# Reordered start of a streaming encoder layer, and v projected transposed

**Profile.** The page is one execution under the profiler, slowest core; times in us unless marked ns, Lnnn a source line. Parts: engine busy times, 40 slices in busy tenths (PEclk is TensorE's granted clock), DMA queues, the critical chain, the costliest instruction groups (busy, mean ns, idle before and its releaser), DMA issues.

```text
span 1923.1 us, 23013 instructions
## 1 busy us (share of the span) xinstructions
PE 1658.4 (86%) x7569; PEld 1283.7 (67%) x7570; DVE 1323.8 (69%) x1780; ACT 798.0 (41%) x1374; POOL 376.5 (20%) x331
## 2 busy tenths in 40 slices
PE   1793799989998999889279999999999999999950
PEld 1682577568855885554168888888888887788840
DVE  3488978986779677533769754775474788474937
ACT  2323333422242321231067653564353677364736
POOL 3213002300330000000122321122121213122228
PEclk9996889998998899779589999999999999999975
DMA  6873325223421434112449795879585999678966
GB/s 199 268 250 142 120 89 196 101 107 107 154 102 69 150 121 153 66 44 77 153 141 367 258 310 176 282 246 306 174 282 161 365 371 375 191 260 285 363 192 263
DMA packets 145867, 386.46 MB, mean 201 GB/s; under 512 B 17486, under 2 KB 27887, under 8 KB 138638
## 3 DMA queue, kind: packets, MB, share of 16 engines
q1 hardware_dynamic: 131662, 334.31, 47.7%
q0 software_dynamic: 14144, 51.39, 11.2%
HBM read 312.27 MB, written 73.40 MB: 201 GB/s over the span
## 4 chain that ended last, share of the span: by engine, by line
PE 67%; DVE 16%; DMA 7%; issue 4%; POOL 4%; ACT 3%; SPq 1%; DVEq 0%; ACTq 0%; POOLq 0%
PE bank L736 13%; PE bank L1164 8%; PE bank L1166 8%; PE bank L1165 8%; DVE big L1696 7%; PE bank L807 6%; DMA arena<-in_w_dram 6%; PE bank L1179 4%; PE bank L1181 4%; PE bank L1180 4%; PE bank L1145 2%; PE bank L761 2%; PE bank L822 1%; PE bank L828 1%; POOL rf L709 1%
## 5 line engine op out<-in xcount | busy, mean ns | idle before, releaser
L1696 DVE SCALAR_TENSOR_TENSOR big<-big,cols 128x512 f32<-128x512 f32 x480 | 350.6, 789 | 3.1
L2137 DVE TENSOR_TENSOR rest<-arena,high 128x1024 fp32r<-128x1024 f32 x256 | 300.4, 1221 | 52.3 <-ACT high L1537 52.1
L1164 PE MATMUL bank<-high,xeh 128*128 128x512 f32 x768 | 305.9, 398 | 16.1 <-DVE xel L2129 16.1
L1166 PE MATMUL bank<-high,xel 128*128 128x512 f32 x768 | 301.1, 392 | 0.0
L1165 PE MATMUL bank<-rest,xeh 128*128 128x512 f32 x768 | 300.5, 391 | 0.0
L1537 ACT CAST high<-arena 128x1024 fp32r<-128x1024 f32 x256 | 253.5, 1052 | 76.9 <-DVE big L2116 38.0
L736 PE MATMUL bank<-xTh,ring 128*128 128x512 f32 x832 | 273.7, 405 | 5.1 <-DVE xTl L1641 5.1
L807 PE MATMUL bank<-arena,big 128*128 128x512 f32 x512 | 230.9, 605 | 1.6 <-ACT big L1312 1.6
L736 PEld LDWEIGHTS bank<-xTh,ring 128*128 128x128 f32 x832 | 162.0, 195 | 45.5 <-DVE xTl L1641 5.8
L1164 PEld LDWEIGHTS bank<-high,xeh 128*128 128x128 f32 x768 | 145.4, 189 | 46.9 <-issue 18.1
L807 PEld LDWEIGHTS bank<-arena,big 128*128 128x128 f32 x512 | 96.9, 194 | 115.6 <-issue 113.8
(11 more groups left out here) (207 smaller groups left out, 2376.9 us busy)
## 6 DMA issues: line engine op xcount, KB each, us to landing
arena<-in_w_dram SPq DMA_DIRECT2D x96, 2048.0 KB, 14.8
ring<-wi_d SPq DMA_DIRECT2D x42, 1024.0 KB, 4.9
wi_d<-ring SPq DMA_DIRECT2D x14, 1024.0 KB, 5.9
big<-in_x_dram SPq DMA_DIRECT2D x16, 512.0 KB, 4.9
res_d<-big SPq DMA_DIRECT2D x16, 512.0 KB, 3.1
arena<-res_d SPq DMA_DIRECT2D x16, 512.0 KB, 5.6
x_d<-arena SPq DMA_DIRECT2D x16, 512.0 KB, 2.7
sum_d<-arena SPq DMA_DIRECT2D x16, 512.0 KB, 3.6
```

Source lines behind the costliest of these rows:

```text
L1164: pe.matmul(dst[:, :], xeh[:, k, :], wh13[s][w][:, k, :], start=(k == 0), stop=False)
L1166: m = pe.matmul(dst[:, :], xel[:, k, :], wh13[s][w][:, k, :], start=False, stop=(k == KD - 1))
L1696: m = dve.scalar_tensor_tensor(mix[c % 2][:, ct, :], u[:, ct, k:k + T], w, mix[c % 2][:, ct, :], ALU.mult, ALU.add)
L2137: dve.tensor_tensor(wl[s][w][:, k2, :], we[s][w][:, k2, :], f32(wh13[s][w][:, k2, :]), ALU.subtract)\
```

**Timings so far.**

| | before |
|---|---|
| median of 3 runs | 1924.71 us (1922.03 to 1924.83) |
| profiled execution, its own time | 1925.0 us |
| span of its trace | 1923.1 us |
| PE busy | 1658.4 us (86%) |
| DVE (VectorE) busy | 1323.8 us (69%) |
| ACT (ScalarE) busy | 798.0 us (41%) |
| DMA, mean rate over the span | 201 GB/s |

**Reference program.**

```python
x = layer_norm(x, ln_in_g, ln_in_b)
proj = x @ w_in[l] + b_in[l]                    # 1024 -> 1792 columns
a, gt = proj[..., :c1], proj[..., c1:c2]        # 512 + 512: conv value and gate
q, k, v = proj[..., c2:c3], proj[..., c3:c4], proj[..., c4:]   # 512 + 128 + 128
conv_out = conformer_conv(a, gt, w_dw[l], ln_conv_g[l], ln_conv_b[l])   # width 31, causal
attn_out = swa_gqa_sinks(q, k, v, sinks[l])     # 8 heads, window of 128
mix = jnp.concatenate([conv_out, attn_out], axis=-1) @ w_out[l] + b_out[l]
x = layer_norm(ALPHA * x + mix, ln_mix_g[l], ln_mix_b[l])
ffn = hier_moe(x, ...)                          # 32 experts, 2 for each token
x = layer_norm(ALPHA * x + ffn, ln_ffn_g[l], ln_ffn_b[l])
```

**Modification.**

- The small loads are split in two groups. The column vectors, the depthwise weights and the sinks (`ROWS`) go first, then the first four weight tiles and the tokens of chunk 0, then the vectors broadcast over all partitions and the router's weights (`SMALL`). The fold of ALPHA into the broadcast vectors moves from the head of VectorE's program to behind six weight tiles.
- The four token tiles of chunk 0 have memory of their own, and each has two PSUM banks of its own for its transposes. Tiles are normalised ahead of the evacuation of earlier ones.
- SyncE stores a weight tile after it has issued the next load, and stores the residual of chunk 0 later.
- v is projected as the other tiles are (channels on partitions), copied by ScalarE, and transposed by TensorE, in chunks 1 to 3 behind the first half of the output projection.
- In chunk 0 the bias of v is added after 56 taps, not 64, and the taps around it are dealt out anew.
- The loads of the last stage count on 8 semaphores, not on 16.

```diff
+        XB0 = (TP, bank[2:4], bank[4:6], bank[6:8])
+        def x_tile(c, j):
+            return rt[:, j - 2, :] if c == 0 and j >= 2 else xt[:, j % 2, :]
+        def x_banks(c, j):
+            return XB0[j] if c == 0 else TP
...
             load_x(0, 0)
             load_x(0, 1)
-            for t, src in SMALL:
-                sp.dma_start(t, src, allow_slow_non_contiguous=True).then_inc(S["ld_small"], 16)
+            for t, src in ROWS:
+                sp.dma_start(t, src, allow_slow_non_contiguous=True).then_inc(S["ld_rows"], 16)
...
-            for n in range(NRAW):
-                load_raw(n)
-            load_x(0, 2)
-            store_res(0, 0)
-            store_tile(0)
-            load_raw(NRAW)
-            store_res(0, 1)
-            load_x(0, 3)
-            for n in range(1, NW):
-                store_tile(n)
+            load_raw(0)
+            load_x0(2)
+            load_raw(1)
+            load_x0(3)
+            load_raw(2)
+            load_raw(3)
+            for t, src in SMALL:
+                sp.dma_start(t, src, allow_slow_non_contiguous=True).then_inc(S["ld_small"], 16)
+            for n in range(NW):
                 if n + NRAW < NW:
                     load_raw(n + NRAW)
-                if n == 3:
-                    store_res(0, 2)
-                    store_res(0, 3)
-                if n == 5:
+                store_tile(n)
+                if 4 <= n < 4 + TT:
+                    store_res(0, n - 4)
+                if n == 8:
                     load_x(1, 0)
                     load_x(1, 1)
...
             def v_tile(c):
                 pe.wait_ge(S["qk_ready"], 5 * c + 2)
-                w = tile(c, NW - 1)
+                project(c, PR[1][:, :], NW - 1).then_inc(S["v_done"], 1)
+
+            def v_transposes(c):
+                pe.wait_ge(S["vT_ready"], c + 1)
                 for j in range(TT):
-                    cols_j = slice(j * P, (j + 1) * P)
-                    for k in range(KD):
-                        for i, (a, b_) in enumerate(((xTh, k), (xTh, KD + k), (xTl, k))):
-                            m = pe.matmul(PR[1][:, cols_j], a[:, k, cols_j], w[:, b_, :],
-                                          start=(k == 0 and i == 0), stop=(k == KD - 1 and i == 2))
-                m.then_inc(S["v_done"], 1)
+                    m = pe.transpose(PR[2][:, j * P:(j + 1) * P], pT[:, j, :], ident[:, :])
+                m.then_inc(S["vtr_done"], 1)
...
                 out_half(c - 1, 0)
+                v_transposes(c)
                 scores(c, 0)
...
             def vT_evac(c):
                 act.wait_ge(S["v_done"], c + 1)
                 act.copy(pT[:, :, :], PR[1][:, :].rearrange("p (j n) -> p j n", j=TT)).then_inc(S["vT_ready"], 1)
...
-            dve.wait_ge(S["c_halo"], 2)
-            ln1(0, 0)
-            ln1(0, 1)
-            for j in range(TT):
-                if j >= 2:
-                    ln1(0, j)
-                tile_rest(j)
-                xT_rest(0, j)
+            dve.wait_ge(S["c_halo"], 2)
+            ln1(0, 0)
+            ln1(0, 1)
+            xT_rest(0, 0)
+            tile_rest(0)
+            ln1(0, 2)
+            xT_rest(0, 1)
+            tile_rest(1)
+            ln1(0, 3)
+            xT_rest(0, 2)
+            tile_rest(2)
+            xT_rest(0, 3)
+            tile_rest(3)
...
-            conv_taps(0, 50, 64)
+            conv_taps(0, 50, 56)
             v_evac(0)
```

More of the change, by code:

```diff
@@ L273, in build @@
         HT = OB
+        XB0 = (TP, bank[2:4], bank[4:6], bank[6:8])
+        def x_banks(c, j):
+            return XB0[j] if c == 0 else TP
         S = {n: sem(n) for n in (
-            "passed", "c_ident", "c_tri", "c_ones", "c_fold", "c_halo", "c_vhalo", "cols_tr", "cols_in",
+            "passed", "c_ident", "c_tri", "c_ones", "c_fold", "c_halo", "c_vhalo", "cols_tr", "cols_in", "ld_rows",
             "ld_small", "w_hi", "w_rest", "xt_gain", "xh_ready", "ld_wout", "ln1_st", "ln1_var", "ln1_rs",
@@ L280, in build @@
             "var_done", "cv_sum", "cv_ready", "cpw_ready", "dg_ready", "bc_done", "crs_ready", "un_ready",
-            "mixc_ready", "q_done", "qk_ready", "v_done", "v_ready", "s_done", "sm_st", "sm_neg", "p_ready",
+            "mixc_ready", "q_done", "qk_ready", "v_done", "vT_ready", "vtr_done", "v_ready", "s_done", "sm_st", "sm_neg", "p_ready",
             "es_ready", "pn_ready", "ptr_done", "pT_ready", "pv_done", "o_ready", "halo_kv", "o_done",
@@ L292, in build @@
         x_in = [sem(f"x_in{i}") for i in range(2)]
+        x0_in = [sem(f"x0_in{i}") for i in range(2)]
         r_in = [sem(f"r_in{i}") for i in range(NRT)]
@@ L297, in build @@
         w2_in = [sem(f"w2_in{i}") for i in range(2)]
-        f_in = [sem(f"f_in{i}") for i in range(NT)]
+        f_in = [sem(f"f_in{i}") for i in range(NT // 2)]
         def at(t, i):
@@ L347, in build @@
         ]
+        ROWS = []
         at_row = 0
@@ L350, in build @@
             n = vec.shape[0] // P
-            SMALL.append((vrow[at_row:at_row + n, :], vec.rearrange("(k p) -> k p", p=P)))
+            ROWS.append((vrow[at_row:at_row + n, :], vec.rearrange("(k p) -> k p", p=P)))
             at_row += n
-        SMALL.append((vrow[at_row:at_row + GQ, :].rearrange("g (a d) -> g a d", a=NKV),
-                      b_in0[Q0:K0].rearrange("(a g d) -> g a d", a=NKV, g=GQ)))
-        SMALL.append((wrow, w_dw0))
+        ROWS.append((vrow[at_row:at_row + GQ, :].rearrange("g (a d) -> g a d", a=NKV),
+                     b_in0[Q0:K0].rearrange("(a g d) -> g a d", a=NKV, g=GQ)))
+        ROWS.append((wrow, w_dw0))
         for g in range(2):
-            SMALL.append((sink_b[g * AC:(g + 1) * AC, :],
+            ROWS.append((sink_b[g * AC:(g + 1) * AC, :],
                           sinks[0].rearrange("(a c g) -> a g c", a=1, g=2)[:, g, :].broadcast_to([AC, GQ])))
-        NSMALL = len(SMALL)
+        NSMALL, NROWS = len(SMALL), len(ROWS)
         block = ctx.enter_context(nc.Block())
@@ L372, in load_x, with load_x0 @@
                 sp.dma_start(xt[:, j % 2, :], x_d[n]).then_inc(x_in[j % 2], 16)
+            def load_x0(j):
+                sp.dma_start(x_tile(0, j), x_d[j]).then_inc(x0_in[j - 2], 16)
             def store_res(c, j):
@@ L380, in load_res @@
                 n = 4 * c + j
-                sp.wait_ge(S["xb_out"], 16 * (n + 1))
+                sp.wait_ge(S["xb_out"], 16 * max(n + 1, TT))
                 if n >= NRT:
@@ L546, in _ @@
             for t in range(NT):
-                sp.dma_start(fin[:, t, :], sum_t[t]).then_inc(f_in[t], 16)
+                if t >= NT // 2:
+                    sp.wait_ge(f_in[t - NT // 2], 16)
+                sp.dma_start(fin[:, t, :], sum_t[t]).then_inc(f_in[t % (NT // 2)], 16)
             for t in range(NT):
@@ L573, in _ @@
                       allow_small_or_imprecise_dtypes=True).then_inc(S["c_tri"], 1)
-            pool.wait_ge(S["ld_small"], 16 * NSMALL)
-            pool.wait_ge(S["c_fold"], 2)
             def rstd(var_sem, rs_sem, n, k):
@@ L586, in residual @@
                     pool.wait_ge(S["xb_out"], 16 * n)
-                pool.tensor_tensor(xb[:, :], xt[:, j % 2, :], ag_b[:, :], ALU.mult).then_inc(S["xb_st"], 1)
+                pool.tensor_tensor(xb[:, :], x_tile(c, j), ag_b[:, :], ALU.mult).then_inc(S["xb_st"], 1)
                 pool.wait_ge(S["xb_st"], n + 1)
@@ L603, in _ @@
                 ln1_rstd(0, j)
+            pool.wait_ge(S["c_fold"], 2)
+            for j in range(TT):
                 residual(0, j)
@@ L717, in x_transposes @@
                     for k in range(4):
-                        m = pe.transpose(TP[h][:, k * P:(k + 1) * P],
-                                         xt[:, j % 2, (4 * h + k) * P:(4 * h + k + 1) * P], ident[:, :])
+                        m = pe.transpose(x_banks(c, j)[h][:, k * P:(k + 1) * P],
+                                         x_tile(c, j)[:, (4 * h + k) * P:(4 * h + k + 1) * P], ident[:, :])
                     m.then_inc(S["xtr_done"], 1)
@@ L916, in middle_period @@
                 x_transposes(c + 1, 0)
-                pe.wait_ge(S["v_ready"], c + 1)
                 out_half(c - 1, 1)
@@ L923, in middle_period @@
                 scores(c, 1)
+                pe.wait_ge(S["v_ready"], c + 1)
                 out_half(c - 1, 2)
@@ L1004, in last_period @@
                 out_half(c - 1, 0)
+                v_transposes(c)
                 scores(c, 0)
+                out_half(c - 1, 1)
                 pe.wait_ge(S["v_ready"], c + 1)
-                out_half(c - 1, 1)
                 out_half(c - 1, 2)
@@ L1095, in _ @@
             pe.wait_ge(S["c_ones"], 3)
-            pe.wait_ge(S["ld_small"], 16 * NSMALL)
+            pe.wait_ge(S["ld_rows"], 16 * NROWS)
             pe.transpose(OB[:, 0:NV], vrow, ident[0:NV, 0:NV])
@@ L1102, in _ @@
             for j in range(TT):
-                if j:
-                    pe.wait_ge(S["xT_ready"], 2 * j)
+                if j == TT - 1:
```

(69 more changed lines are left out.)

**Effect.** New time over old: 0.9846, so faster.

| | before | after |
|---|---|---|
| median | 1924.54 us (1922.03 to 1924.83, 4 runs) | 1892.74 us (1889.64 to 1901.91, 4 runs) |
| span of the profiled execution | 1923.1 us | 1887.9 us |

The ratio is 0.9846, with a 95% interval of 0.9811 to 0.9880: the kernel is 31.8 us faster. The profiled execution of after is the fastest of its four. Run again, beside further runs of before, it took 1893.15 us (1891.84 to 1893.5, 5 runs) against 1924.18, with a ratio of 0.9834 (0.9821 to 0.9848).

What follows compares the result with a forecast made beforehand. The prediction took the start to be bound by loads and ScalarE's tile loop, then projections by TensorE's pace, with VectorE's taps ending the first chunk. Gains 27 - 1 + 2 + 13 = 41 us gave 1884 us, range 1871 to 1902.

Steps and rivals of the forecast that it cites:

- The first projection starts 27 us sooner: Start, chunk 0: small loads split, tiles with own banks; projections start near 35 us, not 62.12, 27 us sooner.
- The projections then run at TensorE's pace, and VectorE's taps move with them: Chunk 0's projections: ten tiles take 56.22 us as before, and VectorE's taps, ending the first chunk, come equally sooner.
- DMA costs 1 us; at worst it starves the start: Start: DMA engines, 89% busy in 70 to 120 us, must move the same bytes in less time; 1 us off the gain.
- the counter-argument: Start: DMA starvation, residual stores and weight tiles held back in turn, start gain lost; about 1932 us, slower given 0.02.
- The bias of v ahead of eight taps gives 2 us: Chunk 0, VectorE nearly full: adding v's bias ahead of eight taps gives some 2 us; all taps still needed.
- v gives 4.7 us in each of chunks 1 to 3, 13 in all: v's projection: 5.47 us plus transposes (half of 0.88), not 10.67; 4.7 us per chunk, 14 in all, 13 counted.

**Why the prediction was right in its direction and 9 us too low.**

I predicted 1884 us with a range of 1871 to 1902, as 27 us from an earlier first projection, less 1 for DMA, plus 2 from the earlier bias of v, plus 13 from the shorter projection of v. Measured were 1892.7 us. The main cause of the gain is twofold, and each half was measured by itself: the new start without the new v took 1910.5 us, 15.0 less than before; the new v without the new start 1910.4 us, 15.1 less. I had counted 28 us for the start and 13 for v. The start brought about half of its share and v somewhat more than its own, so part of the total's closeness is luck.

- **The first projection starts 27 us sooner.** It starts 24.5 us sooner (62.12 to 37.58 us). The mechanism was right: the last small load that the start waits for ended at 13.1 and not at 23.7 us, and with memory and banks of their own for each token tile ScalarE's idle time for the next transposes fell from 4.26 us a tile to 0.57 or less. No kernel took these two apart; by the traces they are 10.6 and 13.9 us. The step was sized a little high: ScalarE began at 15.8 us, not 14, four tiles took 21.0, and VectorE's last low part another 0.7.
- **The projections then run at TensorE's pace, and VectorE's taps move with them.** This step failed, and it is the one that cost the sum. From the first projection to the cast of the last weight tile it took 56.8 us before and 66.8 after, so 10 of the 24.5 us were gone again. The fold of ALPHA moved behind six weight tiles, and with it GpSimd's residual of the first chunk: eight operations of 2.3 to 3.3 us each, which before were done at 70 us, ahead of the first tap at 82.6, now run beside the taps. A tap beside one takes 2.8 to 2.9 us and not 0.75. The first tap and the three groups of taps that meet them took 24.8 us, and 10.2 us once the residual was cut to 16 of 1024 columns. With that cut the last weight tile came 8.9 us sooner, the bias of v in chunk 1 8.3 and the experts' first matmul 7.9, which is most of the 9 to 10 that are missing. (That kernel's total, 1918.4 us, says nothing on this: other residuals made the router fill 50 blocks of tokens and not 48.)
- **The stretched taps cost time because VectorE had become the bound.** With all residuals kept but their stores moved so that SyncE no longer waited 28 us for GpSimd between the weight tiles, the last weight tile was cast at 95.7 and not at 104.4 us, and still chunk 0's taps ended at 216.7 us, as in after (216.6). That kernel as a whole took 1900.6 us, some 8 more than after, all of it lost behind this point; the cause of that is open. With three of the four residuals computed ahead of the taps, the stretch from first projection to the end of the taps fell from 180.3 to 170.0 us. 4.4 us of that were paid back as a later first projection, and the kernel took 1888.5 us beside 1893.2, two times whose intervals overlap.
- **DMA costs 1 us; at worst it starves the start.** It did not. With the residual cut to 16 columns the DMA share in 80 to 90 us rose from 0.86 to 1.03 and TensorE stayed full. The residual stores did hold back weight tiles, as the counter-argument had it (SyncE waited 28.1 us for GpSimd), but as the moved stores show, those tiles were not what chunk 0 ended on. I had named the stores as a way to hold loads up and not asked what the residual's arithmetic would run beside.
- **The bias of v ahead of eight taps gives 2 us.** Between the last weight tile and the end of the taps 3.1 us were gained, of this size. I ran no kernel that isolates it.
- **v gives 4.7 us in each of chunks 1 to 3, 13 in all.** The price of the projection was right: five tiles, v among them, take 27.44 us, so 5.49 each, where v took 10.67 before. The sum for v was about right too (15.1 us alone by the medians, 8.5 to 16.2 by the interval of the ratio, 12.4 at the experts' first matmul), but not the split. In chunk 1 v was worth about 1 us: the chain of waits had TensorE on it there, but VectorE's bias of v ran from 327.67 to 329.6 us with no idle time in front, and TensorE's scores ended at 329.4. The two were tied, and the chain shows only one. In chunk 2 VectorE had been waiting 12.0 us for TensorE, and 7.1 us came out (6.9 with the new v alone), more than 4.7: one of the projection tiles ahead of v also took 5.49 us and not 6.63. Over that tile the granted clock of before was 0.82, part of it at the 1.2 GHz level and part at 2.4, after TensorE had been busy 3.42 of 4.2 us; with the new v alone it was 1.00. What made it fall in the one and not in the other is not shown. In chunk 3 after gained another 5.6 us up to the second norm, with the new v alone 2.5.
- **1.1 us were lost behind the end of chunk 0.** TensorE now waits 10.5 us for the last tap and not 2.4. In the 12 us ahead of the convolution's mean it was busy 2.1 us and not 9.8, and the mean's matmuls then ran at a granted clock of 0.60 (between the levels of 1.2 and 2.4 GHz) and took 6.11 us, where they had 1.00 and took 3.71. Being early at a wait cost clock here.

**What to carry to other kernels.**

When loads at the start are put in a new order, list the work that hangs on those that now come last, and look at which instructions of other engines each piece runs beside in its new place: an engine off the critical path, here GpSimd, can slow the one on it with no wait between them. Two spans in the same trace show the price, an instruction beside such work and the same instruction alone. Before counting a saving on one engine for each of several stages, check in each that the other engine has idle time in front of the join; the chain of waits names only one of two that are tied.

**What the hardware showed that I had not expected.**

A VectorE tap with two operands in SBUF (128x512, fp32) takes 0.75 us alone (0.66 to 0.78 from one to the next) and 2.77 to 2.89 us when a GpSimd tensor_tensor of 128x1024 fp32 runs beside it: 2.0 to 2.1 us more, somewhat less than that operation lasts (2.34 to 2.73 us). GpSimd's own time can grow too, from 2.34 to as much as 3.26 us. The same holds for a tensor_scalar of 128x512 from SBUF to SBUF (0.48 to 2.62 us) and one of 128x1024 (0.81 to 2.88 us). The gating step, which reads one operand from PSUM and one from SBUF, took 0.75 us with the same GpSimd operation beside it (at 55.66 us) and 0.75 without. The Trainium skill, "SBUF — State Buffer", section "Who interferes with whom", states that VectorE and GpSimd share a port pair as an exclusive lock, which a VectorE instruction takes if it has two SBUF inputs (against GpSimd instructions that read SBUF) or runs in a two-port mode, and that the later one blocks until the other ends. This trace agrees: 0.75 against 2.8 us for the tap, and 0.75 in either case for the step with a PSUM operand. Which mode the tensor_scalar ran in no run here shows.
